# A group norm's inverse root as a power on Pool in a two-layer hybrid decoder kernel

## The edit

ScalarE now moves the variance plus epsilon out of PSUM into `rs_`, and Pool raises `rs_` in place to the power of minus one half (`mhalf[:, 0:1]` holds -0.5, `mhalf[:, 1:2]` the epsilon). VectorE's multiply waits for Pool where it waited for ScalarE.

```diff
@@ act_gn
         elif k == 1:
-            tables.need(e, "ln")
             q.wait_ge(p_gn, ("v", u, p))
             q.wait_ge(v_gn, ("q", u, p - 2))
             q.wait_ge(v_gn, ("q", PEND[u], 3))
-            e.activation(out=rs_[:, p % 2, 0:tn], in_=common(it)[:, 0:tn], func=AF.Ln, bias=mhalf[:, 1:2]).then_inc(*a_gn.hit(("ln", u, p), emptied(it)))
-            q.wait_ge(a_gn, ("ln", u, p))
-            e.activation(out=rs_[:, p % 2, 0:tn], in_=rs_[:, p % 2, 0:tn], func=AF.Exp, scale=-0.5).then_inc(*a_gn.hit(("rs", u, p)))
+            e.activation(out=rs_[:, p % 2, 0:tn], in_=common(it)[:, 0:tn], func=AF.Identity, bias=mhalf[:, 1:2]).then_inc(*a_gn.hit(("ve", u, p), emptied(it)))
@@ dve_gn
         elif k == 2:
-            q.wait_ge(a_gn, ("rs", u, p))
+            q.wait_ge(g_gn, ("rs", u, p))
@@ pool_gn
         _, u, p, k = it
-        if k == 2:
+        tn = tok(u)
+        if k == 1:
+            q.wait_ge(a_gn, ("ve", u, p))
+            rs = rs_[:, p % 2, 0:tn]
+            e.tensor_tensor(out=rs, in0=rs, in1=mhalf[:, 0:1].to_broadcast([128, tn]), op=ALU.pow).then_inc(*g_gn.hit(("rs", u, p)))
+        elif k == 2:
             q.wait_ge(v_gn, ("bon", u, p))
-            tn = tok(u)
             e.tensor_tensor(out=yc[:, p % 2, 0:tn], in0=yc[:, p % 2, 0:tn], in1=bon[:, 0:tn], op=ALU.add).then_inc(*g_gn.hit((u, p)))
```

## The computation

```python
RWKV_GN_EPS = 64e-5
_, y = lax.scan(step, S0, xs)
mu = jnp.mean(y, axis=-1, keepdims=True)
var = jnp.mean(jnp.square(y - mu), axis=-1, keepdims=True)
y = ((y - mu) * lax.rsqrt(var + RWKV_GN_EPS)).reshape(B_, T, D_BRANCH) * ln_w + ln_b
bonus = jnp.sum(r * k * r_k, axis=-1, keepdims=True) * v
y = y + bonus.reshape(B_, T, D_BRANCH)
...
y = jnp.concatenate([ya, yb, yc, yd], axis=-1) * jax.nn.silu(gate)
return x + rms_norm(y @ w_out, post_w)
```

## The kernel as it stood

| | |
|---|---|
| time, median of 3 runs | 2200.04 us (2199.96 to 2203.38) |
| span of the profiled execution, slowest core | 2203.0 us (cores 2156.4 to 2203.0) |
| TensorE matmul | 1826.8 us, 83% |
| VectorE | 1102.3 us, 50% |
| ScalarE | 1019.5 us, 46% |
| Pool | 560.4 us, 25% |
| ScalarE table loads | 144, 184.8 us |
| chain that ended last | PE 50%, ACT 13%, issue 11%, DMA 10%, DVE 9%, POOL 4% |

### One profiled run, no edit

One profiled execution on the slowest core, in us unless ns is written; L12 is line 12 of the kernel. 1 busy time (PEld: TensorE's weight loads), 2 busy tenths in 40 slices (PEclk: granted clock), 3 DMA queues, 4 the chain that ended last, 5 costly groups with the idle time before them and its releaser, 6 DMA issues.

```text
span 2203.0 us, 51872 instructions; the slowest of 8 cores (2156.4 to 2203.0 us)
## 1 busy us (share of the span) xinstructions
PE 1826.8 (83%) x19452; PEld 959.7 (44%) x19452; DVE 1102.3 (50%) x1940; ACT 1019.5 (46%) x1788; POOL 560.4 (25%) x886
## 2 busy tenths in 40 slices
PE   5688896898687899888967997989579769799887
PEld 3244452454233344345523553445435656345433
DVE  2354554554154544645645545555534535564353
ACT  4353564432375633625565335454633545633451
POOL 2331332201222210312145114332420321310230
PEclk9899998999898999999988998999889989899999
DMA  9999859979757687683456754623844954373344
GB/s 229 213 210 243 163 136 203 170 195 196 200 130 215 142 173 164 184 228 126 140 160 144 164 155 149 206 92 117 222 171 146 287 181 160 105 249 117 97 176 162
DMA packets 92323, 381.12 MB, mean 173 GB/s; under 512 B 11648, under 2 KB 12288, under 8 KB 86144
## 3 DMA queue, kind: packets, MB, share of 16 engines
q1 hardware_dynamic: 69104, 256.55, 37.0%
q0 software_dynamic: 22976, 121.26, 27.6%
HBM read 397.29 MB, written 93.32 MB: 223 GB/s over the span
## 4 chain that ended last, share of the span: by engine, by line
PE 50%; ACT 13%; issue 11%; DMA 10%; DVE 9%; POOL 4%; SPq 1%; another core or an unknown queue 1%; DVEq 0%; ACTq 0%; POOLq 0%
PE dense L765 23%; PE dense L760 11%; PE solve L788 7%; PE comm L788 3%; ACT L221 2%; PE dense L762 2%; DMA sb_xt<-x 2%; DMA wsc_U<-sb_wbuf 2%; DMA sb_wsT_s<-wsT_p 2%; ACT sb_xn L1008 1%; POOL sb_tab L1712 1%; ACT sb_tp L1120 1%; DMA sb_xr<-x 1%; ACT sb_shb L1048 1%; PE comm L721 1%
## 5 line engine op out<-in xcount | busy, mean ns | idle before, releaser
L765 PE MATMUL dense<-sb_hT,sb_wbuf 128*128 128x512 bf16 (+3 forms) x4608 | 1019.9, 373 | 137.3 <-DVE sb_rk L1279 40.2
L765 PEld LDWEIGHTS dense<-sb_hT,sb_wbuf 128*128 128x128 bf16 x4608 | 435.5, 102 | 580.7 <-issue 233.4
L760 PE MATMUL dense<-sb_wbuf,sb_yT 128*128 128x512 bf16 x1408 | 337.2, 389 | 19.4 <-issue 6.2
L760 PEld LDWEIGHTS dense<-sb_wbuf,sb_yT 128*128 128x128 bf16 x1408 | 130.4, 99 | 173.3 <-issue 37.9
L788 PE MATMUL solve<-sb_PR 64*64 64x64 bf16 (+1 forms) x5632 | 147.6, 202 | 57.3 <-issue 18.3
L221 ACT ACT_TABLE_LOAD x144 | 184.8, 1283 | 3.6 <-PEq L452 1.1
L1326 DVE TENSOR_TENSOR sb_PR<-solve,sb_cb 128x512 bf16<-128x512 f32 x256 | 164.1, 682 | 39.3 <-PE solve L788 36.1
L788 PEld LDWEIGHTS solve<-sb_PR 64*64 64x64 bf16 x5632 | 127.7, 110 | 123.0 <-issue 122.5
L1676 POOL TENSOR_TENSOR sb_Hf<-sb_hs,sb_sC 128x256 f32<-128x256 f32 x64 | 44.3, 692 | 469.1 <-DVE sb_hs L1359 468.9
L1079 ACT ACTIVATE dense<-dense 128x512 f32<-128x512 f32 x88 | 51.3, 582 | 240.2 <-DVE sb_hT L1285 237.2
L1127 ACT CAST sb_PR<-solve 128x512 bf16<-128x512 f32 x160 | 93.8, 586 | 119.2 <-PE solve L788 105.2
(11 more groups left out here) (207 smaller groups left out, 2597.8 us busy)
## 6 DMA issues: line engine op xcount, KB each, us to landing
sb_wbuf<-wsc_O SPq DMA_DIRECT2D x80, 512.0 KB, 8.0
sb_wbuf<-wsc_A SPq DMA_DIRECT2D x76, 512.0 KB, 5.4
sb_wbuf<-w_in_p POOLq DMA_DIRECT2D x47, 512.0 KB, 13.1
wsc_O<-w_out_p POOLq DMA_DIRECT2D x32, 512.0 KB, 9.1
sb_wbuf<-wsc_C SPq DMA_DIRECT2D x20, 512.0 KB, 5.5
sb_xt<-x SPq DMA_DIRECT2D x9, 1024.0 KB, 7.8
sb_wbuf<-wsc_X SPq DMA_DIRECT2D x17, 512.0 KB
sb_wbuf<-wsc_GA SPq DMA_DIRECT2D x16, 512.0 KB
```

Of the source, the lines that this page charges most:

```text
L760: mm = e.matmul(P[:, :], lhsT=yT[:, k, c * 128:(c + 1) * 128], rhs=wide(k), start=s_, stop=t_)
L765: mm = e.matmul(P[:, 0:m], lhsT=wt[:, k, :], rhs=hh[:, k, tn - m:tn], start=s_, stop=t_)
```

## Forecast, written ahead of the run

The prediction took Pool's power to hold up VectorE, the shared banks and TensorE (83% busy). 2200 + 20 x (17 - 2.9) = 282 + 4 x (8.5 - 2.9) = 22 + 31 gave about 2530 us, range 2200 to 3500.

## Measured

Change in run time: +77.6%.

The changed kernel takes 3936.34 us (median of 4 runs, 3908.0 to 3991.11) against 2201.71 us before in the same session: the ratio is 1.7761, 95% interval 1.7654 to 1.7869, and the medians differ by 1735 us. It lies above the range that was given.

What follows compares the result with a forecast made beforehand.

Steps and rivals of the forecast that it cites:

- slower, because VectorE, the shared banks and TensorE stop behind a long power: Group norm's tail: a late inverse root holds VectorE's multiply, then the three shared banks, then TensorE; slower had chance 0.81.
- 17 us a power: Pool's power over 128x512: estimated 17 us, the middle by ratio of 1.37 and 217 us; 8.5 us over 128x256.
- The upper one: Upper bound for Pool's power: 638 ns against a copy's 214 ns, up to 0.42 us a column, 217 us for 512.
- The remark that a single column so far above a copy speaks of a long routine: Reason given for taking 17 us: one column's power, 638 ns against 214 ns, suggests a long routine for each element.
- a fixed slack of 2.9 us is hidden under each power: Between the end of the exponential's predecessor (2112.34 us) and VectorE's multiply (2115.23 us): 2.9 us taken off each power.
- the slower clock after each stop: TensorE after idling: eight matmuls take 3.23 us in place of 1.89, so 24 x 1.3 = 31 us more.
- nothing is credited for the table loads: ScalarE loses most of two table loads of 1.28 us per pair of heads; no gain counted, since ScalarE will stand waiting.
- The sum: Whole kernel: 2200 + 282 + 22 + 31, about 2530 us, for the start, 20 larger powers, 4 smaller, and TensorE's matmuls.
- The path that was named: In the group norm's tail: a late root holds VectorE at its multiply, then the three shared banks, then TensorE.

## Looking back

### Why the prediction was right in its way and wrong in its size

The main cause is the price of one instruction: Pool's power takes 160 ns a column, 81.96 us over 128x512, and the 24 of them are 1803.8 us of Pool, of which 1713 us arrive in the time (2201.71 to 3915.04 us; the median of all four runs is 3936.34 us). With a multiply in the power's place and all else the same the kernel took 1.0001 times the time before (0.9958 to 1.0043). Pool takes its work in one fixed order, so everything queued behind a power waits with it: with powers of that length added to the kernel before, where nobody reads their result, the kernel took 3993.29 us.

- **Forecast: slower, because VectorE, the shared banks and TensorE stop behind a long power.** Right. In the last unit's norm TensorE stands from 3489.92 to 3566.96 us, for 77 us of an 82 us power.
- **Forecast: 17 us a power, the middle by ratio between 1.37 us (an add of that size) and 217 us (0.42 us a column, from one column's power less one column's copy).** This step failed, and it is nearly the whole of the miss: with the measured price in its place the sum comes within 2% of the time. The measured 82 us lies between the bounds, nearly five times the middle. The two bounds are a factor of 158 apart, and a middle taken between them had no row behind it. The upper one was itself built on a difference of starts: by the slope between 256 and 512 columns, 160 of the 638 ns for one column belong to the column. The remark that a single column so far above a copy speaks of a long routine was sound and should have carried more weight than the middle did. The Trainium skill, "GPSIMD Engine Reference", section 3.1, has about 2.6 cycles at 1.2 GHz for an element of a two-input add, an estimate of 2.2 ns; the trace before has (1367 - 725) / 256 = 2.5 ns a column, from 20 bonus adds over 512 columns and 4 over 256, so the two are near each other for the add. By the traces a power costs 64 times as much a column.
- **Forecast: a fixed slack of 2.9 us is hidden under each power.** A fixed slack is right, its size was put too low. With the 31 us for the slower clock taken off again, the forecast had 2.9 - 1.3 = 1.6 us a power hidden on balance; measured on balance are (1803.8 - 1713) / 24 = 3.8 us over the whole change, 3.7 us with the power cut to 104 of 512 columns (17.0 us each), and (1854.1 - 1783.6) / 24 = 2.9 us with the power that nobody reads.
- **Forecast: the slower clock after each stop adds 24 x 1.3 = 31 us.** Near enough for TensorE's work: its busy time rose by 28.5 us between the slowest cores of the two traces. The mean granted clock of those cores fell from 0.933 to 0.746 (full speed is 2.4 GHz), mostly in stretches at the level of 1.2 GHz where TensorE had nothing to do. How much of the 28.5 us lies on the path no run shows. The 1.3 us came from a single stop in the trace before:

```profile
2106.09 0.39 PE L925 MATMUL comm<-sb_qT,sb_kx 64*128 64x256 bf16 x4 [2.21 <-ACT sb_pexp L1170]
2106.41 3.23 PE L762 MATMUL dense<-sb_wbuf,sb_hT 128*128 128x512 bf16 x8
...
2110.28 1.89 PE L762 MATMUL dense<-sb_wbuf,sb_hT 128*128 128x512 bf16 x8
```

- **Forecast: nothing is credited for the table loads.** Right in effect: 32 loads and 24 exponentials fewer, ScalarE's busy time down by 56 us (2.3 us a pair, where the forecast counted 3.2 us removed), and with the multiply on Pool the time did not fall (1.0001, the interval reaches down to 0.9958, or 9 us); with neither power nor multiply on Pool the fastest run was 8 us below the fastest of before.
- **The sum.** With its own price it comes near: the kernel with powers of 17.0 us took 2496.03 us, where the sum said 2530. With 82 us put in, the same sum gives 2200 + 20 x 79.1 + 4 x 38.2 + 31 = 3966 us against 3915.04 measured. Both times it is too high, by 34 and 51 us, about 2 us for each of the 24 powers: the slack that was put too low.
- **The path that was named is narrower than the true one.** The forecast had VectorE held at its multiply. That is 313.6 of the 1811 us that VectorE's six largest waits on Pool sum to; the rest are waits for copies, one-column roots and a gate multiply that stood behind a power. With the power added to the kernel before, where nobody reads its result and the multiply never waits, the kernel took 3993.29 us: Pool's order alone is enough to stop the others. The forecast number didn't suffer, since either wait costs about the length of the power, but that was luck: the forecast had no term for what stands behind the power.

### What to carry to other kernels

A price for one column says little of the price for 512: it holds the start and one column, and the two can't be told apart without a second size. An operation that isn't an add, a multiply or a copy is timed alone at two sizes before it is put on a tile. An engine that is 25% busy isn't free for long instructions: its queue runs in order, and where it also carries one-column copies and roots that others wait for, an instruction longer than the slack (3 to 4 us here) stops the whole core.

### What the runs showed of the hardware

- Pool's power costs the same a column for real variances, for one constant base, in pieces of 64 and in one piece: 165, 164 (104 columns in 17.04 us), 161 (256 columns in 41.13 us) and 160 ns (512 columns), each with the start of the instruction in it.
- A second operand of one column, spread over 512, doesn't make a Pool instruction dear: the multiply took 1.04 us (median), less than the 1.37 us of the add of two full tiles.
- A table load takes 1283 ns in every one of the 144, and where the next work is ready, ScalarE goes on right behind it:

```profile
2113.34 0.63 ACT L1153 ACTIVATE sb_gsq<-sb_yc 128x512 bf16<-128x512 f32 x1 [0.28 <-DVE sb_yc L1376]
2113.99 1.28 ACT L221 ACT_TABLE_LOAD   x1
2115.29 0.60 ACT L1070 ACTIVATE sb_vg<-dense 128x512 bf16<-128x512 f32 x1
```

  These are rows of ScalarE's timeline before. The Trainium skill, "ScalarE: Activation LUTs", section "What ACT_TABLE_LOAD costs", has 1283 ns and a drain of about 1380 ns beside it for a switch; the first number agrees, the second doesn't show in these rows, where 20 ns lie ahead of the load and 20 ns behind it.
